# First two units multiplied by column halves of the tokens, the first half through all k tiles while the rest of the input is loaded, turned and copied

**Trace summary.** The page is one execution under the profiler, slowest core; times in us unless marked ns, Lnnn a source line. Parts: engine busy times, 40 slices in busy tenths (PEclk is TensorE's granted clock), DMA queues, the critical chain, the costliest instruction groups (busy, mean ns, idle before and its releaser), DMA issues.

```text
span 1040.5 us, 20875 instructions
## 1 busy us (share of the span) xinstructions
PE 1029.4 (99%) x8235; PEld 1024.6 (98%) x8235; DVE 788.4 (76%) x1496; ACT 514.1 (49%) x943; POOL 216.7 (21%) x191
## 2 busy tenths in 40 slices
PE   9999999999999999999999999999999999999996
PEld 8999999999999999999999999999999999999996
DVE  6985589997899986554755556588558899789996
ACT  6453366644666664433232223445336664466654
POOL 1101221212122111310332223210012222222210
PEclk9999999999999999999999999999999999999998
DMA  8439787888878576445354224543777887987852
GB/s 229 116 62 199 172 176 170 175 177 180 179 163 173 102 149 126 77 67 83 67 81 75 69 70 73 144 92 87 178 161 155 178 176 167 188 177 171 179 108 98
DMA packets 216154, 142.13 MB, mean 137 GB/s; under 512 B 8684, under 2 KB 213652, under 8 KB 215928
## 3 DMA queue, kind: packets, MB, share of 16 engines
q1 hardware_dynamic: 159784, 110.46, 40.9%
q0 software_dynamic: 56192, 30.31, 23.0%
q10 hardware_dynamic: 80, 0.02, 0.0%
HBM read 135.80 MB, written 3.29 MB: 134 GB/s over the span
## 4 chain that ended last, share of the span: by engine, by line
PE 96%; DMA 1%; DVE 1%; issue 1%; ACT 0%; SPq 0%; DVEq 0%; ACTq 0%
PE dense L885 44%; PE dense L761 35%; PE core_banks L885 7%; PE core_banks L761 3%; PE dense L831 1%; DMA sum_ident<-sq 1%; PE core_banks L1131 1%; PE core_banks L1116 1%; PE core_banks L1134 1%; PE core_banks L1106 1%; DMA x_tok<-in_x_prompt 1%; PE core_banks L1143 0%; PE core_banks L1100 0%; PE core_banks L1102 0%; PE core_banks L1017 0%
## 5 line engine op out<-in xcount | busy, mean ns | idle before, releaser
L1319 ACT ACTIVATE w_hi<-w_src 128x512 fp32r<-128x512 f32 x182 | 113.2, 628 | 93.6 <-PE dense L885 52.2
L1319 ACT ACTIVATE w_hi<-w_raw 128x512 fp32r<-128x512 f32 x182 | 112.0, 628 | 74.2 <-PE dense L885 45.2
L885 PE MATMUL dense<-h_op,w_hi 128*128 128x272 f32 x768 | 147.1, 290 | 0.0
L1782 DVE TENSOR_TENSOR w_lo<-w_raw,w_hi 128x512 fp32r<-128x512 f32 x182 | 124.0, 689 | 28.6 <-ACT w_hi L1319 26.5
L1782 DVE TENSOR_TENSOR w_lo<-w_src,w_hi 128x512 fp32r<-128x512 f32 x182 | 123.9, 688 | 26.8 <-ACT w_hi L1319 26.3
L761 PE MATMUL dense<-xg_hi,w_hi 128*128 128x272 f32 x672 | 141.5, 292 | 0.0
L761 PE MATMUL dense<-xg_hi,w_lo 128*128 128x272 f32 x672 | 138.4, 288 | 0.0
L761 PE MATMUL dense<-xg_lo,w_hi 128*128 128x272 f32 x672 | 138.1, 287 | 0.0
L885 PE MATMUL dense<-x_op_hi,w_lo 128*128 128x272 f32 x432 | 124.5, 288 | 0.0
L885 PE MATMUL dense<-x_late_hi,w_lo 128*128 128x272 f32 x432 | 124.5, 288 | 0.0
L885 PE MATMUL dense<-x_late_hi,w_hi 128*128 128x272 f32 x432 | 124.4, 288 | 0.0
(11 more groups left out here) (366 smaller groups left out, 2388.9 us busy)
## 6 DMA issues: line engine op xcount, KB each, us to landing
w_raw<-in_w_ffn_up SPq DMA_DIRECT2D x43, 512.0 KB, 5.0
w_src<-in_w_ffn_gate SPq DMA_DIRECT2D x36, 512.0 KB, 5.5
w_raw<-in_w_in SPq DMA_DIRECT2D x31, 512.0 KB, 9.2
w_src<-in_w_ffn_gate POOLq DMA_DIRECT2D x36, 256.0 KB, 5.8
w_raw<-in_w_ffn_up POOLq DMA_DIRECT2D x36, 256.0 KB, 5.7
w_src<-in_w_ffn_down SPq DMA_DIRECT2D x16, 512.0 KB, 5.7
w_raw<-in_w_ffn_down SPq DMA_DIRECT2D x16, 512.0 KB, 5.6
w_raw<-in_w_ffn_down SPq DMA_DIRECT2D x16, 384.0 KB, 5.6
```

Of the source, the lines that this page charges most:

```text
L885: last = nc.tensor.matmul(out, w[:, k, :], x, start=o in OPENS and k == 0 and m == 0, stop=k == KH - 1 and m == 2, skip_group_check=o not ...
L1319: nc.scalar.activation(block_of(w_hi, n, o), source(e, o), ACT.Copy).then_inc(block_hi, 1)
L1782: nc.vector.tensor_tensor(block_of(w_lo, n, o), source(g % 2, o), block_of(w_hi, n, o).bitcast(F32), ALU.subtract)\
```

**Timings so far.**

- median of 3 runs: 1042.59 us (1041.88 to 1042.71)
- time of the profiled execution: 1042.24 us
- its span in the profile: 1040.5 us
- mean granted TensorE clock (1.0 is full speed): 0.997
- TensorE matmul busy: 1029.4 us (99%)
- VectorE, ScalarE, GpSimd busy: 76%, 49%, 21%
- TensorE's share of the chain that ended last: 96%
- TensorE busy from 0 to 12 us: 9.58 of 12 us
- TensorE busy from 12 to 25 us: 13.00 of 13 us
- VectorE busy from 25 to 37 us: 11.85 of 12 us

**Computes.**

```python
def rms_norm(x, g):
    xf = x.astype(jnp.float32)
    y = xf * lax.rsqrt(jnp.mean(xf * xf, axis=-1, keepdims=True) + EPS)
    return (y * g.astype(jnp.float32)).astype(x.dtype)

def swiglu(x, wg, wu, wd):
    return (jax.nn.silu(x @ wg) * (x @ wu)) @ wd

x = x + 0.5 * swiglu(rms_norm(x, g_ffn1), w_ffn1_gate, w_ffn1_up, w_ffn1_down)
# then a mixer (mLSTM and retention heads), a second SwiGLU, a final rms_norm
```

**Patch.** Units 0 and 1 are no longer multiplied with both token halves for each k tile. The first half of the tokens (columns 0 to 271: chunks 0 and 1, and 16 tokens of chunk 2, the piece called "early") goes through all 8 k tiles first, then the second half. The 16 early tokens are loaded and turned by themselves; the rest of chunk 2, chunk 3 and the sample tokens are loaded behind the weights of units 0 and 1, and turned inside the matmuls of the first half (chunk 2 ahead of k tile 6) and between the halves (chunk 3, samples). `xg` is made in halves, with a release for each. The first gains are turned by themselves, ahead of the others. The squares of chunks 1 to 3 and of the samples, the mean squares and the norm's turning move behind the two units: ScalarE makes the squares behind the `hi` of unit 2's weight and ahead of unit 3's, and TensorE turns the norm ahead of k tile 6 of unit 2.

The diff, cut to its core:

```diff
-    X_ORDER = (0, 1, NC, 2, 3)
-
+    EARLY = TH - 2 * P
     SAMPLE_PARTS = P // TS
     SAMPLE_COLS = D // SAMPLE_PARTS
     SAMPLE_TURNS = SAMPLE_COLS // P
     assert TS * SAMPLE_PARTS == P and SAMPLE_TURNS * P * SAMPLE_PARTS == D
...
+    X_MOVED = ((0, 0), (0, 1), (1, 0), (1, 1), "early", (2, 0), (2, 1), (3, 0), (3, 1), NC)
+    X_BY_DVE = ((0, 0), (1, 0), "early", (1, 1), (3, 0), NC, (3, 1))
+    X_BY_ACT = ((0, 1), (2, 0), (2, 1))
...
             def load_x(c):
...
+                if c == 2:
+                    sp.dma_start(x_tok[EARLY:P, c, :], x_prompt[0, 2 * P + EARLY:3 * P, :]).then_inc(x_loaded[c], 16)
                 elif c < NC:
                     sp.dma_start(x_tok[:, c, :], x_prompt[0, CH[c], :]).then_inc(x_loaded[c], 16)
                 else:
...
             load_x(0)
             load_x(1)
-            load_x(NC)
-            load_x(2)
+            sp.dma_start(x_tok[0:EARLY, 2, :], x_prompt[0, 2 * P:2 * P + EARLY, :]).then_inc(x_early_loaded, 16)
             def load_quarter(u, q):
                 k = slice(q * DT // 4, (q + 1) * DT // 4)
                 sp.dma_start(w_raw[:, u, k, :], w_rows((w_ffn1_gate, w_ffn1_up)[u])[:, k, 0:P]).then_inc(quarter_loaded[u][q], 16)
             load_quarter(0, 0)
-            load_x(3)
             load_quarter(1, 0)
             load_quarter(0, 1)
             load_quarter(1, 1)
             sp.dma_start(w_raw[:, 0, DT // 2:DT, :], w_rows(w_ffn1_gate)[:, DT // 2:DT, 0:P]).then_inc(w_loaded[0], 16)
             sp.dma_start(w_raw[:, 1, DT // 2:DT, :], w_rows(w_ffn1_up)[:, DT // 2:DT, 0:P]).then_inc(w_loaded[1], 16)
+            load_x(2)
+            load_x(3)
+            load_x(NC)
...
+            def move_x(piece):
+                c, half = piece
+                pe.wait_ge(x_loaded[c], 16)
+                bank = dense[c][:, half, :] if c < 2 else X[:, half + 2 * (c - 2), :]
+                for k in range(DT // 2):
+                    j = half * DT // 2 + k
+                    last = nc.tensor.transpose(bank[:, k * P:(k + 1) * P], x_tok[:, c, j * P:(j + 1) * P], ident[:, :])
+                last.then_inc(x_moved, 1)
             def first_products():
                 parts = {"hh": (w_hi, xg[0]), "hl": (w_hi, xg[1]), "lh": (w_lo, xg[0])}
...
+                order = [(0, "hh", 0), (1, "hh", 0), (0, "lh", 0), (0, "hl", 0), (1, "lh", 0), (1, "hl", 0)]
+                for k in range(1, DT):
+                    order += [(0, "hh", k), (1, "hh", k), (0, "lh", k), (1, "lh", k), (0, "hl", k), (1, "hl", k)]
+                for half in range(2):
+                    for m, (u, part, k) in enumerate(order):
+                        if half == 0 and m == 6 * 4:
+                            pe.wait_ge(gains_loaded, 16 * 5)
+                            pe.wait_ge(gains_ready, 1)
+                            nc.tensor.transpose(X[:, 3, 0:5 * DT], gain_rows[:, :], ident[0:5 * DT, 0:5 * DT]).then_inc(gains_moved, 1)
+                        if half == 0 and m == 6 * 6:
+                            pe.wait_ge(x_early_loaded, 16)
+                            move_x((2, 0))
+                            move_x((2, 1))
+                        w, x = parts[part]
+                        if part == "hh":
+                            if k < DT // 2:
+                                pe.wait_ge(quarter_hi[u], k // 2 + 1)
+                            else:
+                                pe.wait_ge(w_hi_ready, u + 1)
+                            pe.wait_ge((first_xg_hi, xg_hi_ready)[half], k + 1)
+                        elif part == "hl":
+                            pe.wait_ge((first_xg_lo, xg_lo_ready)[half], k + 1)
+                        elif k < DT // 2:
+                            pe.wait_ge(quarter_lo[u], k // 2 + 1)
                         else:
...
+                            pe.wait_ge(w_lo_ready, u + 1)
                         last = nc.tensor.matmul(bank_of(u)[:, half, 0:TH], w[:, u, k, :], x(k)[:, half * TH:(half + 1) * TH],
                                                 start=part == "hh" and k == 0, stop=part == "hl" and k == DT - 1)
...
+                        if half and part == "hl" and k == DT - 1:
+                            last.then_inc(unit_done, 1)
+                    if half == 0:
+                        pe.wait_ge(x_taken, X_BY_DVE.index("early") + 1)
+                        move_x((3, 0))
+                        pe.wait_ge(gains_ready, 2)
+                        move_x((3, 1))
+                        pe.wait_ge(x_loaded[NC], 16)
+                        pe.wait_ge(x_taken_act, X_BY_ACT.index((2, 0)) + 1)
+                        for j in range(SAMPLE_TURNS):
+                            last = nc.tensor.transpose(X[:, 0, j * P:(j + 1) * P], x_tok[:, NC, j * P:(j + 1) * P], ident[:, :])
+                        last.then_inc(x_moved, 1)
+            def sum_sample():
+                pe.wait_ge(picks_ready, 1)
+                pe.wait_ge(x_summed, 2)
+                nc.tensor.matmul(X[0:TS, 0, 0:1], sample_pick[:, :], x_sums[:, NC:NC + 1], start=True, stop=True)\
+                    .then_inc(sample_summed, 1)
...
                     if u == 2 and n == 0:
-                        pe.wait_ge(gains_ready, 1)
+                        pe.wait_ge(x_taken, len(X_BY_DVE))
+                        product(s, bank_of(t), *xg, range(2), True, False)
+                        sum_sample()
+                        product(s, bank_of(t), *xg, range(2, 6), False, False)
+                        norm_sums_of(0)
+                        product(s, bank_of(t), *xg, range(6, DT), False, True).then_inc(unit_done, 1)
+                        continue
...
+            move_x((0, 0))
+            move_x((0, 1))
+            pe.wait_ge(first_gain_loaded, 16)
+            nc.tensor.transpose(X[:, 3, 0:DT], gain_rows[0:DT, :], ident[0:DT, 0:DT]).then_inc(gains_moved, 1)
+            move_x((1, 0))
+            move_x((1, 1))
+            pe.wait_ge(x_early_loaded, 16)
+            for j in range(DT):
+                last = nc.tensor.transpose(X[:, 2, j * EARLY:(j + 1) * EARLY], x_tok[0:EARLY, 2, j * P:(j + 1) * P],
+                                           ident[0:EARLY, 0:EARLY])
+            last.then_inc(x_moved, 1)
             turn_dummies(KEEP_WARM)
             ffn(0, 0)
...
+                    if u + 2 < 2 * STD and (n or u != 1):
                         split_hi(0, s + 2, 0)
+                    if n == 0 and u == 0:
+                        square_x(1, NC)
+                        square_x(2, 1)
+                        square_x(3, 2)
+                        square_x(4, 3)
+                        split_hi(0, s + 3, 0)
...
+            def first_xg_to_hi(half, j):
+                cols = HALF_COLS[half]
+                if half == 0:
+                    act.wait_ge(gains_ready, 1)
+                    act.wait_ge(x_taken, X_BY_DVE.index("early" if j < DT // 2 else (1, 1)) + 1)
+                    if j >= DT // 2:
+                        act.wait_ge(x_taken_act, X_BY_ACT.index((0, 1)) + 1)
+                else:
+                    act.wait_ge(x_taken, X_BY_DVE.index(NC if j < DT // 2 else (3, 1)) + 1)
+                    act.wait_ge(x_taken_act, X_BY_ACT.index((2, j // (DT // 2))) + 1)
+                nc.scalar.activation(xg_hi[:, j, cols], xT[:, j, cols], ACT.Copy, scale=gains[:, G_FFN1 + j:G_FFN1 + j + 1])\
+                    .then_inc((first_xg_hi, xg_hi_ready)[half], 1)
+            square_x(0, 0)
             act.wait_ge(gains_moved, 1)
...
+            nc.scalar.activation(gains[:, 0:DT], X[:, 3, 0:DT], ACT.Copy).then_inc(gains_ready, 1)
+            take_x((0, 1))
...
+            first_xg_to_hi(0, 0)
+            quarter_to_hi(1, 0)
+            first_xg_to_hi(0, 1)
+            quarter_to_hi(0, 1)
+            quarter_to_hi(1, 1)
+            first_xg_to_hi(0, 2)
+            first_xg_to_hi(0, 3)
+            for u in range(2):
+                act.wait_ge(w_loaded[u], 16)
+                nc.scalar.activation(w_hi[:, u, DT // 2:DT, :], w_raw[:, u, DT // 2:DT, :], ACT.Copy).then_inc(w_hi_ready, 1)
+            for j in range(DT // 2, DT):
+                first_xg_to_hi(0, j)
+                if j == DT // 2:
+                    act.wait_ge(gains_moved, 2)
+                    nc.scalar.activation(gains[:, DT:5 * DT], X[:, 3, DT:5 * DT], ACT.Copy).then_inc(gains_ready, 1)
+            take_x((2, 0))
+            take_x((2, 1))
...
+                    if u + 2 < 2 * STD and (n or u != 1):
                         split_lo(0, s + 2, 0)
+                    if n == 0 and u == 0:
+                        mean_squares()
+                        split_lo(0, s + 3, 0)
...
+            def first_xg_to_lo(half, j):
+                cols = HALF_COLS[half]
+                dve.wait_ge((first_xg_hi, xg_hi_ready)[half], j + 1)
+                nc.vector.scalar_tensor_tensor(xg_lo[:, j, cols], xT[:, j, cols], gains[:, G_FFN1 + j:G_FFN1 + j + 1],
```

(119 more changed lines are left out.)

**Forecast.** TensorE was taken to bound the stage: -3.7 (start) + 2.2 (turns) + 2.2 (waits) = +0.7 us, with unit 4's wait of 0.5 about +1 us, so 1043.5 us, range 1041.0 to 1045.8 us.

**Effect.** New time over old: 1.0055, so slower.

The kernel with the change took 1048.38 us (median of 6 runs, 1047.72 to 1048.74), the kernel before 1042.65 us (median of 6, 1041.88 to 1043.47). The ratio is 1.0055, with a 95% interval of 1.0042 to 1.0068: slower by 5.7 us, outside the predicted range.

A forecast was written before the change was run, and what follows sets the result against it.

The forecast's parts named there:

- Start, 8.1 us predicted: Units 0 and 1: with only the early tokens and half of xg needed, the first product starts at about 8.1 us.
- The gain of 3.7 us: TensorE's stream: the first product was to start 3.7 us earlier than in the kernel before.
- Turns and waits in the two units, +2.2 and +2.2 us predicted: TensorE, units 0 and 1: 19 added turns cost 2.2 us; waits cost 1.3 us inside and 0.9 us between the halves.
- VectorE's row of 5.5 us: VectorE's work from early copy to xg_lo of k tile 4: about 5.5 us against TensorE's 3.3, so TensorE waits 1.3 us.
- +0.7: Units 0 and 1 on TensorE: earlier start, added turns and waits sum to a loss of 0.7 us.
- Eviction of unit 0 at 30.5 us predicted: VectorE: four squares now ahead of the norm move unit 0's eviction from 24.6 to about 30.5 us.
- A delay near 5 us overdraws these 3.6 us a little, and unit 4 waits about 0.5 us: Late VectorE at w_lo of unit 4, ready 33.3 us, needed 36.9 us: TensorE waits there about 0.5 us.
- The rival: VectorE, late by more than 5 us, also holds up units 5 to 7: 1045.5 us; chance of slower 0.18.

**Why the prediction was wrong.**

**The main cause.** The loss of 5.7 us comes from the late norm, which the change moved out of the first two units into the third. With only that part of the change in the kernel before, the time was 1048.43 us, as long as with all of it (1048.38 us); with the column halves kept and the norm put back, 1043.61 us; with the norm turned two k tiles sooner inside unit 2, 1045.94 us. The row scale of the norm came at 32.16 instead of 23.83 us, so VectorE, which needs it to evict unit 0, began that at 32.82 instead of 24.61 us. From there to unit 7's eviction VectorE has nearly no gap: it took 36.6 us for this before, and 35.1, 35.4 and 35.1 us in the three kernels with the late norm. So its lateness of 8.2 us was still 6.7 us at unit 7. Behind unit 7 TensorE needs a bank that ScalarE copies out only after it has rounded unit 7's result, and stood idle for 2.23 us. One size does not fit yet: with the late norm alone VectorE evicted unit 7 at 65.91 us, 2.0 us sooner than with the whole change, and the median was no shorter. Of the fastest of these executions (1047.34 us) the trace shows 0.8 us more idle time ahead of the first down unit, for a weight that landed late; the rest is open.

**Start, 8.1 us predicted.** It was 9.48 us in the profile of the changed kernel and 8.76 us with the norm put back. The gain of 3.7 us was too large by 1.4 and 0.7 us. The prediction let 2.5 us pass from the first of chunk 1's turns (5.6 us) to the first product; in both profiles it was 2.8 us. And these turns began later, at 5.99 us with the norm put back, where they waited for the chunk to land, and at 6.68 us in the changed kernel, where chunk 0's eight turns had taken 1.9 us and not 1.0.

**Turns and waits in the two units, +2.2 and +2.2 us predicted.** The turns were 2.2 us: 0.79 us for chunk 2, 1.26 us for chunk 3 and the samples, 0.12 us for the gains (the forecast's own 19 turns at 0.11 us make 2.1). The waits: from 9.48 to 26.52 us are 17.04 us, less 11.95 for 96 products and less 2.2 for the turns leaves 2.9 us, 1.16 us of it between the halves where 0.9 was forecast. Inside the first half 1.5 us were lost, 0.8 us of it at k tile 4, where 1.3 was forecast from VectorE's row of 5.5 us ahead of `xg_lo` of k tile 4 (the pieces listed for it add up to 5.2 us; it took 5.1). But the first wait there was for ScalarE, whose `xg_hi` of k tile 4 stood behind two weight halves and ended at 13.3 us; VectorE's `xg_lo` followed at 13.83 us, and TensorE waited for that too. So the sizes were nearly right, and the wait was only in part the one described. In all, TensorE lost 2.5 us in these two units (unit 2 starts 1.7 us later, though the norm's 0.8 us are no longer inside) where +0.7 was forecast; most of that gap is the later start.

**Eviction of unit 0 at 30.5 us predicted.** It was 32.82 us, 2.3 us later. 1.4 us were lost by the norm's fixed place in unit 2: GpSimd had inverted the roots of the mean squares by 29.95 us, and TensorE turned them at 31.36. With the turning two k tiles sooner `rstd` came 1.07 us sooner and the kernel took 1045.94 us.

**"A delay near 5 us overdraws these 3.6 us a little, and unit 4 waits about 0.5 us".** This is the step that failed. The prediction said that VectorE, late with its row of work, would hold TensorE up once, at `w_lo` of unit 4, where it had 3.6 us of room, and took the rest of the delay as absorbed. Unit 4 did wait, 0.46 us, but the size agrees by chance: VectorE was 7.0 us late there and not 5 (by the prediction's own times, 30.5 against 24.6 us, it would have been 5.9), and TensorE some 3 us late and not 0.7. VectorE gave back only 1.5 of its 8.2 us up to unit 7, and carried the rest to its next customers. The smallest room found along the row was at the bank behind unit 7. In the kernel before ScalarE had copied this bank by 63.02 us and TensorE began the product that goes into it at 63.66 us: 0.6 us of room. 6.7 us late, less 0.6, is 6.1 us; in the changed kernel this product began 6.1 us later, at 69.76 us, and the span grew by 6.0.

**The rival.** The prediction named this way as the strongest to a slower end, VectorE holding up units 5 to 7, and gave it 1045.5 us and the smaller chance. Units 5 to 7 were not held up; the mixer's block products behind them were. Its price was half of what it cost, as the delay was taken for little more than 5 us.

**The halves by themselves.** With the norm put back the kernel took 1043.61 us, 1.4 us over the kernel before (ratio 1.0003 to 1.0021). The earlier start (3.0 us in that profile) is eaten by the turns now inside the products and by the wait between the halves: unit 2 starts 2.1 us later. So this part did not pay here either. The forecast for it, +0.7 us, had the right sign, and half the size of the median (the interval runs from 0.3 to 2.2 us). That it came so near is in part luck: TensorE reached unit 2 2.1 us later but the first down unit only 1.2 us later, as 0.73 us for which it stood idle ahead of that unit in the kernel before were gone, and the prediction did not have this.

The share of busy time does not show this. The Trainium skill, Perfetto Trace Analysis, section Identifying the Most-Contended Engine, takes the engine of highest occupancy and optimizes it first, and for TensorE it goes by the share of peak arithmetic and the busy share of the weight loads, not by that of the matmuls. By the weight loads in the profile of the kernel before that is TensorE, 98% against VectorE's 76%. In this stretch the traces decide otherwise: VectorE, busy 11.34 of 12 us from 44 to 56 us in the changed kernel, set the end. The section Optimization Strategy of the same page of the Trainium skill says that the most-contended engine can change over time where a kernel has several regimes, and with that the traces agree.

**What to carry to other kernels.**

Before work is moved later, ask who waits for its result and how full that engine is from there on: here an engine busy 94% of a stretch of 36 us (33.65 of 35.82) gave back 1.5 of 8.2 us. The room to reckon with is the smallest along its whole row up to its last customer (0.6 us here), not that of the first one met (3.6 us). And when a small result (here a row scale, 0.6 us to spread) starts a long row on another engine, its place in the order can be worth more than what it costs the engine that makes it: two k tiles sooner, with the same instructions, took 2.0 us off what the change costs.

**Not expected of the hardware.**

TensorE's pace in the first microseconds differed between profiles of kernels that begin alike on TensorE. Chunk 0's eight turns took 1.04 us before and with the norm put back, but 1.91 us with the change and 1.92 us with the norm two k tiles sooner (with the late norm alone the turns of chunks 0 and 1 stand together in one row, 2.32 us for 16):

```profile
4.64 1.91 PE L812 MATMUL dense<-sum_ident,x_tok 128*128 128x128 f32 x8
```

That is 0.215 us for each weight load against 0.107 us later, the same two to one as between the warm-up products ahead of them and the later turns, though the profile gives a granted clock of 1.00 for 4 to 6 us in all of them. The Trainium skill, TensorE: Matmul & The Clock Gate, section What's actually happening, says that the number of slow matmuls at the start differs from run to run of one kernel. These four profiles don't contradict it, but one execution of each kernel can't show it.
